# Feeding the router from an unscaled x, summing the gates behind the mixers and filling TensorE's waits in a two-layer hybrid trunk

**Trace summary.** The page is one execution under the profiler, slowest core; times in us unless marked ns, Lnnn a source line. Parts: engine busy times, 40 slices in busy tenths (PEclk is TensorE's granted clock), DMA queues, the critical chain, the costliest instruction groups (busy, mean ns, idle before and its releaser), DMA issues.

```text
span 1980.5 us, 30936 instructions
## 1 busy us (share of the span) xinstructions
PE 1880.3 (95%) x10098; PEld 1601.2 (81%) x10098; DVE 1545.7 (78%) x1993; ACT 1238.9 (63%) x1607; POOL 26.8 (1%) x37
## 2 busy tenths in 40 slices
PE   3999998899998999989799999999999999999996
PEld 3789886799997798867688888888888888888885
DVE  6776677654556865665699998999989999899997
ACT  2454443465545445434588787887878778787784
POOL 2000000000000000000100000000000000000000
PEclk8999998999999999999799999999999999999998
DMA  9985677556665854756299999998999999999992
GB/s 293 295 240 163 200 230 235 161 171 190 190 181 185 228 160 130 230 186 239 92 377 375 322 382 334 375 375 321 383 332 375 374 325 382 329 375 377 326 380 107
DMA packets 327332, 541.09 MB, mean 273 GB/s; under 512 B 20499, under 2 KB 140105, under 8 KB 327257
## 3 DMA queue, kind: packets, MB, share of 16 engines
q1 hardware_dynamic: 318354, 534.85, 78.6%
q10 hardware_dynamic: 8552, 5.15, 0.9%
q0 software_dynamic: 352, 0.12, 0.1%
HBM read 538.96 MB, written 1.09 MB: 273 GB/s over the span
## 4 chain that ended last, share of the span: by engine, by line
PE 86%; DVE 8%; issue 2%; ACT 2%; DMA 1%; SPq 0%; DVEq 0%; ACTq 0%
PE ps L1168 26%; PE ps L1170 25%; PE ps L1169 25%; DVE mod L1703 2%; PE ps L1372 2%; PE ps L1522 2%; DVE w_lo L1693 2%; PE ps L1499 1%; PE ps L1327 1%; DMA raw<-in_w_mod 1%; PE ps L1209 1%; PE ps L1347 1%; ACT prob L978 1%; DVE merged L1817 1%; DVE lifted L1814 1%
## 5 line engine op out<-in xcount | busy, mean ns | idle before, releaser
L1919 DVE TENSOR_TENSOR e_lo<-e_raw,e_hi 128x1024 fp32r<-128x1024 f32 x672 | 786.7, 1220 | 29.0 <-ACT e_hi L1055 12.2
L1055 ACT ACTIVATE e_hi<-e_raw 128x1024 fp32r<-128x1024 f32 x672 | 704.5, 1062 | 160.6 <-PE ps L1170 160.5
L1168 PE MATMUL ps<-e_hi,xg_hi 128*128 128x512 f32 x896 | 355.0, 396 | 1.4 <-issue 1.4
L1170 PE MATMUL ps<-e_hi,xg_lo 128*128 128x512 f32 x896 | 350.0, 391 | 0.0
L1169 PE MATMUL ps<-e_lo,xg_hi 128*128 128x512 f32 x896 | 349.6, 390 | 0.0
L1693 DVE TENSOR_TENSOR w_lo<-raw,w_hi 128x1024 fp32r<-128x1024 f32 x184 | 219.6, 1199 | 94.4 <-ACT w_hi L932 90.5
L1168 PE MATMUL ps<-ht_hi,w_hi 128*128 128x256 f32 x864 | 250.4, 290 | 8.5 <-ACT vals L952 5.7
L1170 PE MATMUL ps<-ht_hi,w_lo 128*128 128x256 f32 x864 | 246.3, 285 | 0.0
L1169 PE MATMUL ps<-ht_lo,w_hi 128*128 128x256 f32 x864 | 246.2, 285 | 0.0
L932 ACT ACTIVATE w_hi<-raw 128x1024 fp32r<-128x1024 f32 x184 | 189.0, 1035 | 77.8 <-PE ps L1170 46.0
L1170 PEld LDWEIGHTS ps<-e_hi,xg_lo 128*128 128x128 f32 x896 | 168.6, 188 | 36.2
(11 more groups left out here) (226 smaller groups left out, 2317.0 us busy)
## 6 DMA issues: line engine op xcount, KB each, us to landing
e_raw<-in_w_exp_gate SPq DMA_DIRECT2D x224, 512.0 KB, 5.5
e_raw<-in_w_exp_up SPq DMA_DIRECT2D x224, 512.0 KB, 6.0
e_raw<-in_w_exp_down SPq DMA_DIRECT2D x224, 512.0 KB, 5.4
raw<-in_w_in SPq DMA_DIRECT2D x136, 512.0 KB, 5.1
raw<-in_w_mod SPq DMA_DIRECT2D x96, 512.0 KB, 5.1
raw<-in_w_ff_gate SPq DMA_DIRECT2D x22, 512.0 KB, 4.4
raw<-in_w_ff_up SPq DMA_DIRECT2D x22, 512.0 KB, 4.0
raw<-in_w_ff_down SPq DMA_DIRECT2D x22, 512.0 KB, 4.4
```

The costliest lines, as they stand in the source:

```text
L1055: A(e_hi[:, hl, :], e_raw[:, slot, :], copy).then_inc(e_high, 1)
L1168: mm(dst, lhs[0], rhs[0], start=start, stop=False)
L1170: return mm(dst, lhs[1], rhs[0], start=False, stop=stop)
L1919: TT(e_lo[:, k % HE, :], e_raw[:, k % RE, :], e_hi[:, k % HE, :].bitcast(F32), ALU.subtract)\
```

**Timings so far.**

| | before |
|---|---|
| median of 3 runs | 1982.76 us (1980.11 to 1983.51) |
| profiled execution, its own time | 1982.27 us |
| span of the profile | 1980.5 us |
| TensorE busy | 1880.3 us (95%) |
| VectorE busy | 1545.7 us (78%) |
| ScalarE busy | 1238.9 us (63%) |
| mean granted TensorE clock | 0.977 of full |
| read from memory | 538.96 MB, 273 GB/s over the span |

**Task.**

```python
for l in range(2):
    mod = silu(c) @ w_mod[l] + b_mod[l]
    sh1, sc1, g1, sh2, sc2, g2 = split(mod, 6)
    h = rms_norm(x, norm_mix_g[l]) * (1 + sc1) + sh1
    x = x + g1 * hybrid_mixer(h, ...)       # three attention branches, gates, w_out
    h = rms_norm(x, norm_ffn_g[l]) * (1 + sc2) + sh2
    f = swiglu(h, ...) if l == 0 else moe_swiglu(h, w_router, ...)
    x = x + g2 * f
return rms_norm(x, final_norm_g)

def moe_swiglu(h, w_router, wg, wu, wd):    # 8 experts of width 3584, top 2
    top_val, top_idx = top_k(h @ w_router, 2)
    gate = sum(one_hot(top_idx, 8) * softmax(top_val)[..., None], axis=-2)
    return sum(gate[..., e:e+1] * swiglu(h, wg[e], wu[e], wd[e]) for e in range(8))
```

**Modification.**

- Layer 0's and layer 1's second gate (`mod` part 2, columns 1024 to 2047) are summed over the partitions behind the mixer (layer 0) and in the router (layer 1) instead of inside the mixers; ScalarE copies them back.
- `keep_busy` issues products that nobody reads, at places where TensorE is to wait.
- VectorE's modulation steps are put into a list, of which at most two stay behind as new ones come; they are taken after the bias step and the probabilities of a task, or before a load needs their buffer.
- The bias rows of branches B and C are loaded by SyncE, one of four transfers at each of tasks 1 to 4, instead of all by ScalarE at task 2.
- The router takes x times the norm's gain and scale without the factor per token. x is turned as it is, its first half of columns within the last projection. The factor and the logits of the shift are applied to the logits. Column sums and the logits of the shift move into and ahead of the projection.
- The token-wise norm is made by VectorE after membership, GpSimd scales three of four pieces; the first gather takes the float32 rows with 16 products instead of the two split parts with 32, and the split of the rows for the other gathers moves into the first expert.

The diff, cut (semaphores, buffers of `u_hi` and `u_lo` and some context are left out):

```diff
@@ -216,7 +216,8 @@
-    return (part, n) in ((1, 0), (1, 1), (2, 2), (2, 3)) or l == 1 and part > 0
+    return (part, n) in ((1, 0), (1, 1)) or l == 1 and part > 0 and (part, n) not in ((2, 2), (2, 3))
@@ -224,6 +225,7 @@
     def __init__(self, w):
         self.raw_n = self.split_n = self.mod_n = 0
+        self.mod_needed = -1
         self.landed = [0] * R
         self.cumsum = 0
@@ -250,6 +252,10 @@
         u.landed = self.landed[u.raw]
         u.waits = self.owner[u.raw]
+        if u.waits is not None and u.waits[0] == "mod":
+            self.mod_needed = max(self.mod_needed, u.waits[1])
+        u.needs = self.mod_needed
         if u.mod is None:
             u.split = self.split_n
@@ -706,6 +722,16 @@
                         src = src[a["l"]] if a["src"] != "final_norm_g" else src
                         sp.dma_start(gain[:], src.partition_broadcast(P)).then_inc(gain_landed, 16)
+                    elif kind == "scores" and name == "mix0" and 0 < a["t"] <= G + 1:
+                        gr = a["t"] - 1
+                        r = 2 * A_HEADS + gr
+                        sp.wait_ge(bias_rows, 16)
+                        if gr < G:
+                            rows = (bias[:, r:2 * A_HEADS + G * B_HEADS:G, :], toeplitz(2 * A_HEADS + gr * B_HEADS, B_HEADS))
+                        else:
+                            rows = (bias[:, N_BIAS:N_BIAS + 1, :], toeplitz(N_BIAS, 1))
+                        sp.dma_start(*rows).then_inc(bias_late, 16)
                     elif u is not None:
                         if u.waits is not None:
@@ -823,18 +849,17 @@
             mod_begin(1, 2, 4)
-            pool.wait_ge(misc_read, plan.part_ready[1, 2])
-            for i in range(NT):
-                pool.wait_ge(x_ready, 8 + NT + i + 1)
-                for half in range(2):
-                    c_ = slice(half * 512, (half + 1) * 512)
-                    g.tensor_tensor(htok[:, i, c_], x[:, i, c_], A2[:, c_], ALU.mult).then_inc(x_scaled, 1)
-            pool.wait_ge(x_ready, 12)
+            pool.wait_ge(x_ready, 9)
             g.iota(iota_s[:], pattern=[[P, 2], [1, P]], base=0, channel_multiplier=0,
                    allow_small_or_imprecise_dtypes=True).then_inc(e_consts, 1)
             g.memset(pick_t[:].bitcast(F32), 0.0).then_inc(e_consts, 1)
             g.memset(table[:], 0.0).then_inc(e_consts, 1)
+            pool.wait_ge(misc_read, plan.part_ready[1, 2])
+            for i, half in ((0, 0), (1, 0), (0, 1)):
+                pool.wait_ge(x_ready, 8 + NT * half + i + 1)
+                c_ = slice(half * 512, (half + 1) * 512)
+                g.tensor_tensor(htok[:, i, c_], x[:, i, c_], A2[:, c_], ALU.mult).then_inc(x_scaled, 1)
             pool.wait_ge(hl_done, NT)
             g.memset(moe[:], 0.0).then_inc(e_consts, 1)
@@ -874,6 +899,17 @@
                         rounded(kb - 1)
                 rounded(KB - 1)
+            def gate_rows(l, h):
+                act.wait_ge(gate_mm, 2 * l + h + 1)
+                A(mod[:, 2, D + h * 512:D + (h + 1) * 512], ps[:, 3 + h if l else 5 - h, :], copy).then_inc(gate_read, 1)
+            def router_high(kb):
+                act.wait_ge(xt_done, 6 * KB + 8 * (kb // 4) + 4 + kb % 4 + 1)
+                at_ = (kb // 4) * S
+                A(u_hi[:, kb, :], ps[:, XT[3][kb % 4], at_:at_ + S], ACT.Identity, scale=mcol[:, 3, 0, kb:kb + 1])                    .then_inc(hx_high, 1)
             bias_loads = [(rel[:, 0:N_BIAS], rel_bias), (buck[:], buckets), (block_sb[:], blocked)]
@@ -904,19 +940,6 @@
             act.wait_ge(bias_rows, 16)
-            def toeplitz(row, count):
-                return bass.AP(scratch.tensor, row * NJ, [[1, P], [NJ, count], [1, S]])
-            def bias_of_b_and_c():
-                r = 2 * A_HEADS
-                for gr in range(G):
-                    act.dma_start(bias[:, r + gr:r + G * B_HEADS:G, :], toeplitz(r + gr * B_HEADS, B_HEADS))\
-                        .then_inc(bias_late, 16)
-                act.dma_start(bias[:, N_BIAS:N_BIAS + 1, :], toeplitz(N_BIAS, 1)).then_inc(bias_late, 16)
             def turn_high(k, scale=1.0):
@@ -994,6 +1015,10 @@
                             act.wait_ge(x_ready, 8 * l + i + 1)
                             squares(i, 0, hh if l else None)
+                        if l:
+                            act.wait_ge(col_ready, 8)
+                            for kb in range(4):
+                                router_high(kb)
                     for u in highs * own_first:
                         high(u)
@@ -1002,6 +1027,11 @@
                     act.wait_ge(x_ready, 8 * l + NT + i + 1)
                     squares(i, 1, hh if l else None)
+                if l:
+                    for kb in range(4, KB):
+                        router_high(kb)
+                for h in range(2 * (l == 0)):
+                    gate_rows(l, h)
             def dense_high(k, it=0):
@@ -1098,19 +1128,24 @@
                     act.wait_ge(low_done, plan.split_n)
                     unit(0, 0, 0)
-                    unit(0, 0, 1)
-                    norm_high(3)
                     act.wait_ge(router_raw, 1)
                     A(ft[:], ps[0:NE, 7, 0:S], copy).then_inc(router_copied, 1)
-                    for i in range(NT):
-                        act.wait_ge(h_ready, 2 * i + 2)
-                        A(hh[:, i, :], htok[:, i, :], copy).then_inc(hh_done, 1)
-                for j in range(2 * (n == 0), 5):
+                for j in range(n == 0, 5):
                     unit(0, 0, j)
-                gathered(e0 + 1)
                 if n == 0:
+                    for half in range(2):
+                        act.wait_ge(e_gather, half + 1)
+                        copied = A(xg_hi[:, 4 * half:4 * half + 4, :], ps[:, 5 + half, :].rearrange("p (k t) -> p k t", k=4), copy)
+                        copied.then_inc(x0_high, 1)
                     act.wait_ge(route_exp_in, 1)
                     A(route[:, 0, :, 1:2], route[:, 0, :, 0:1], ACT.Exp).then_inc(route_exp, 1)
+                    for h in range(2):
+                        gate_rows(1, h)
+                    for i in range(NT):
+                        A(hh[:, i, :], htok[:, i, :], copy).then_inc(hh_done, 1)
+                else:
+                    gathered(e0 + 1)
                 expert(0, fresh=True)
                 with act.Fori(1, NE - 1) as e:
@@ -1196,6 +1231,12 @@
                 last.then_inc(col_sums, 1)
+            def gate_sum(l, h):
+                pe.wait_ge(mod_used, 16 * (3 * l + 3))
+                mm(ps[:, 3 + h if l else 5 - h, :], ones[:], mod[:, 2, D + h * 512:D + (h + 1) * 512], start=True, stop=True)                    .then_inc(gate_mm, 1)
             def turn_x(n):
@@ -1204,17 +1245,45 @@
                         if XT[n][kb // 2] == SUMS[n][j]:
                             pe.wait_ge(col_ready, 2 * n + 1 + j)
+                    if n == 1 and kb == 4:
+                        pe.wait_ge(gate_read, 2)
                     for i in range(NT):
                         at_ = (kb % 2) * S + i * P
...
                            start=True, stop=True).then_inc(xt_done, 1)
+            def keep_busy(bank, count):
+                for _ in range(count):
+                    mm(ps[:, bank, :], ones[:], tri[:].rearrange("p i s -> p (i s)"), start=True, stop=True)
             def thin(n, hi, lo):
...
                                    kb == 0, kb == KB - 1)
                 return last
+            def turn_raw(half, i):
+                pe.wait_ge(x_ready, 8 + NT * half + i + 1)
+                if half:
+                    pe.wait_ge(hx_low, 3 * KB + 4)
+                for kb in range(4 * half, 4 * half + 4):
+                    at_ = half * S + i * P
+                    pe.transpose(ps[:, XT[3][kb % 4], at_:at_ + P], x[:, i, kb * P:(kb + 1) * P], ident[:])                        .then_inc(xt_done, 1)
+            def logits_of_shift():
+                pe.wait_ge(col_ready, 8)
+                for kb in range(KB):
+                    last = mm(ps[:, 6, 32:32 + NE], mcol[:, 3, 1, kb:kb + 1].to_broadcast([P, P]), wr[:, kb, :],
+                              start=kb == 0, stop=kb == KB - 1)
+                last.then_inc(shift_logits, 1)
             def first_two(n, banks, weights):
@@ -1257,6 +1326,12 @@
                     elif kind in ("v", "gate", "lift", "out"):
                         off, hi, lo = 0, ht_hi, ht_lo
+                        if l and kind == "out" and a["n"] == 1:
+                            if a["k0"] == 2:
+                                logits_of_shift()
+                            elif a["k0"] == 4:
+                                for i in range(NT):
+                                    turn_raw(0, i)
                         if kind == "lift":
                             off, hi, lo = (0, 4, 7)[a["b"]], ot_hi, ot_lo
@@ -1382,6 +1457,8 @@
                         turn_merged(l)
                         sum_columns(2 * l + 1, 0)
+                        if l:
```

(141 more changed lines are left out.)

**Forecast.** TensorE was taken to set the pace almost everywhere up to the router, with nothing shortening its work from the first expert product on. Gains of 7 + 3.4 + 3 + 1 = 14.4 us gave 1968 us, between 1958 and 1977 us.

**After the run.** Slower: a run takes 1.1% more time than it did.

The changed kernel takes 2003.08 us (median of 4 runs, 1999.68 to 2008.02), the kernel before in the same rounds 1981.67 us (1980.11 to 1983.51). The ratio is 1.0109, with a 95% interval of 1.0095 to 1.0124: slower by 21 us, where 14 us less were forecast.

A forecast was written before the change was run, and what follows sets the result against it.

The forecast's parts named there:

- The stalls: In the mixers: holding back modulation steps and spreading bias rows may return a fifth of 15.6 us idle TensorE, 3 us.
- late buffers as a way to the other side: Load buffers freed late at the DMA limit, with filler and gate sums at half clock: together 1987 us; slower 0.04.
- The passage from the second mixer to the experts: From the second mixer's last product to the first expert, less work added in projection and first expert: net 7 us gained.
- 8 for turning and splitting x early: Behind the mixer's last product: most of the 5.51 us turn and half of the splitting leave the way, 8 us.
- 3 for the gather: First gather: 7.06 us shrink to perhaps 4 us with half the matmuls in full float32, 3 us gained.
- 3 us of added work: In the output projection: column sum, shift's logits and eight transposes add about 3 us of TensorE work.
- The 1 us put down for two more subtractions in the first expert: In the first expert: VectorE gets two more subtractions, costing 1 us.
- The row sums, 3.4 us: In the mixers: the gates' four row sums leave for waits, at 0.87 us each on the chain, 3.4 us gained.
- The unread products, 1 us: Filler products may raise TensorE's clock, 0.65 of full between 944 and 956 us: 1 us gained.

**Why the prediction was wrong.**

**The main cause.** The forecast was 1968 us; 2003.08 us were measured against 1981.67 us before. The list of held-back modulation steps costs more than all the rest gains. In the changed kernel with the steps taken in order again the time is 1966.44 us, so the list costs it 36.6 us by the medians (ratios to the kernel before of 0.991 and 1.0109); put alone into the kernel before it costs 31.6 us (2015.67 against 1984.11 us, which is the kernel before in the rounds of these runs). It costs this because the modulation matrix and the weights pass through one ring of six buffers, filled in order by one queue: a step that is put off keeps its buffer, and SyncE cannot issue that buffer's next load, or any load behind it. A held step is taken not ahead of the load that needs its buffer but when VectorE has come to the very unit that this load brings, so the load starts then and its 4 to 10 us stand in the chain. Early in the first mixer SyncE issued nothing for 8 us, then the load that had waited for a step, and the weight unit's load behind it. ScalarE's waits for loads of the input weights rose from 29.8 to 99.7 us, and DMA's share of the chain from 1% to 5%. With the steps still held back, but taken four units ahead of the load that needs the buffer, the time is 1955.29 us: it is mainly the time at which buffers come free that costs, not the bunching of the steps. The other suspect, the bias rows in SyncE's queue, has a small share at most: with them back on ScalarE's queue the kernel took 1998.96 us.

In the Trainium skill's page "DMA: Bandwidth & Descriptors", section "Anatomy of one DMA — SWDGE (gpsimd) path", a DMA engine does not wait on semaphores; a wait is made by the issuing sequencer before it hands the transfer over. The section is on transfers that GpSimd issues and these are SyncE's, but the traces agree: SyncE's waits for modulation steps grew from 84.8 to 261.7 us, while the DMA share of the first 20 us of the mixer fell from 0.86 to 0.47.

**The stalls, "a fifth of that, 3 us".** This is the step that failed. The prediction counted 15.6 us in which TensorE was idle (5.4 us between 78 and 105 us and 10.2 us in the second mixer) and let holding back modulation steps and spreading the bias rows return a fifth of it. It counted what VectorE would do sooner and left out what the held steps hold. In place of 3 us gained, the held steps cost 36.6 us. The fault was there to be read: the steps read `raw`, SyncE waits for `mod_used` before it loads a buffer, and the trace before showed that stretch near the DMA's limit (DMA share 1.03 between 78 and 105 us). The prediction did name late buffers as a way to the other side, but it coupled them with unread products at half clock, priced the two together at 1987 us and gave any slowdown 4%. The kernel came out 16 us beyond that, and with the four unread products ahead of the gather at full clock, 3.54 us and not the 7 us feared. With the buffers freed in time the step is right in kind: compared with the steps in order 8.3 us were gained in the later part of the first mixer, 2.6 us lost ahead of it.

**The passage from the second mixer to the experts, 7 us net.** The net came out near, 8.7 us in the changed kernel (173.4 to 164.7 us from the turn of the merged rows to the gather of the second expert), but errors offset each other in it. Behind the last product of the mixer the prediction had 11 us gained, 8 for turning and splitting x early and 3 for the gather; 15.3 us were (33.7 to 18.4 us). Inside the projection it had 3 us of added work; 7.2 us were lost there (25.2 to 32.4 us from the turn to the last product): 1.8 us for the second column sum, 1.95 us for the logits of the shift, 0.87 us for the eight transposes, and 2.6 us in which a wait of 1.35 us and 4 us at a granted clock of 0.57 stand. The gather went from 7.06 to 3.59 us, but not by its halved products: in the kernel before the second expert's gather, with all 32 split products, took 3.52 us at full clock, and the first one ran at 0.50. The gain is the clock's, and the unread products ahead of it take 3.54 us of it back; from the end of the rank sums to the end of the gather it took 9.2 us before and 7.1 us after. The 1 us put down for two more subtractions in the first expert is about what was seen: TensorE waited there 0.86 us for VectorE. It is hidden in the time from the first product to the next gather (114.6 us before, 113.9 us after), as the first products there started 0.43 us apart before, at half clock, and 0.23 us apart after. In two other variants, one with the steps in order and one with the bias rows moved back, the same passage gained 2.2 and 3.8 us only; the granted clock fell in it to 0.50 in stretches of both.

**The row sums, 3.4 us.** Four sums of gate rows were to leave the mixers, at 0.87 us each. This term was too small. The end of the second mixer, where two of the four leave TensorE's way, became 6.7 us shorter for 1.7 us of products, so more than the products went; that the waits around them (VectorE's and ScalarE's reads of the one bank) went too is argued, and the two were not timed apart.

**The unread products, 1 us.** Too small. Without them the kernel with the steps in order took 1970.74 us, ratio 0.9943, against 1966.44 us, ratio 0.991: 4 to 6 us, of which the stage with the two turns of x shows 1.8 us. The turn of x behind the dense sub-layer was on the chain for 5.67 us before, in 32 records, and 3.18 us in 26 with them. Ahead of the first gather they stand in the chain themselves, for 5.23 us at a lower clock in this kernel, and give next to nothing: from the turn of the merged rows to the second gather it took 171.5 us without them and 171.2 us with them. The Trainium skill's page "TensorE: Matmul & The Clock Gate", section "What's actually happening", has the slow state as the default and activity as what releases it; the trace agrees for the wait behind the dense sub-layer, with a granted clock of 1.00 where the engine was kept at work and 0.88 where it waited.

**The rest of the sum.** The prediction had 7 + 3.4 + 1 = 11.4 us without the held-back steps; the kernel without them gained 17.7 us, though its passage to the experts gave 2.2 us of the 7. The other terms were, in all, too cautious; the one with the wrong sign decided.

**What to carry to other kernels.**

Before work is put off, ask what it holds: with a ring of buffers and one queue in order, a step off the critical path that comes late delays every load behind its buffer, and the whole landing time shows up in the chain. The deadline of what is put off should be the issue of the load that needs the buffer, some units ahead, and not the use of what that load brings; here that one index turned the whole change from 21 us of loss into 28.8 us of gain. One distance was tried, four units with six buffers. If all engines and the DMA share fall together in a stretch, look for a load that was asked for late.

**What the runs showed of the hardware.**

TensorE's clock fell while it was busy all the time. Ahead of the output projection the changed kernel runs 32 records of column sums with one column each (two sums in a row) where the kernel before ran 16; the views of the stretches behind it, before and then changed (us, TensorE busy, granted clock, DMA share, GB/s):

```profile
918.76:922.76 4.00, 4.00 (x30) 1.00 0.58 164
922.76:926.76 4.00, 4.00 (x20) 1.00 0.94 308
```

```profile
945.36:949.36 4.00, 4.00 (x37) 1.00 0.44 153
949.36:953.36 4.00, 4.00 (x14) 0.57 0.77 240
```

The kernel with the steps in order has it twice, the second time behind the eight-column products of the shift's logits:

```profile
910.22:914.22 4.00, 4.00 (x15) 0.50 0.89 208
...
930.22:934.22 4.00, 4.00 (x15) 0.50 0.03 12
```

Its products behind the sums start 0.43 us apart instead of 0.23. The clock is at its lower level, 1.2 GHz, with a busy time of 4.00 of 4 us, so a busy row is no sign of a full clock.

What makes it fall is open. The number of narrow products does not decide it: the kernel before with the list of held-back steps added ran 16 records of column sums, as the kernel before did, and its clock fell too.

```profile
950.83:954.83 4.00, 4.00 (x28) 0.85 0.52 164
954.83:958.83 4.00, 4.00 (x15) 0.72 1.01 317
```

And behind the same logits of the shift the changed kernel kept the full clock:

```profile
969.36:973.36 4.00, 4.00 (x23) 1.00 0.02 5
```

A run that spreads or widens the narrow products was not made. What the runs do show is that the same instructions took 164.7 us or 171.2 us from the turn of the merged rows to the second gather, and that the second came with a granted clock of 0.50 in two stretches where the first had 0.57 in one.
